# The prompt's expert units placed by a second table, of the room VectorE leaves at each dense point of the sample, instead of by the points' durations

### What does this kernel compute?

```python
proj = h @ lp['w_in']                                   # cq, ckv, kr, hy_in, gates
attn = _mla_attend(qn, qr, kn, kr_keys, v)              # 8 heads, 4 blocks of 128 queries in the sample
for o in range(HY_ORDER):                               # two long convolutions, through a spectrum
    y = parts[o + 1] * _bidir_long_conv(y, filt[:, o, 0], filt[:, o, 1], bias[o])
g_a, g_b = jnp.split(jax.nn.sigmoid(gates), 2, axis=-1)
merged = g_a * (attn @ lp['w_oa']) + g_b * (hy @ lp['w_ob'])
x = x + gate1 * (merged @ lp['w_out'])
# experts: 8 heads x 16 of 16384 neurons for each token, 128 in all
s = jnp.einsum('thpk,hpnk->thpn', (xt @ wq).reshape(T, P_HEADS, 2, KEY_HALF), sub_keys)
...
u = jnp.take(u_tab, i_i, axis=0)
a = jax.nn.gelu(jnp.einsum('td,thkd->thk', x_i, u))
return jnp.einsum('thk,thkd->td', a * g_i, jnp.take(v_tab, i_i, axis=0))
```

### Which lines change?

A second table, `room`, has one number for each dense point of the sample ahead of the query points: 2.7 for an attention head, 6 for a column of the Hyena input, 0 or 0.5 for the points at which u is transformed and multiplied and y transformed back, 18 for each gate point, 1.5 for an output piece, none for the second norm. `spread` now walks that table. The number of units, their order among themselves and every instruction stay as they are; only the dense point behind which each unit stands differs. `pace` stays in use for the number of points alone.

```diff
--- before.py
+++ after.py
@@ -111,6 +111,14 @@
                 at += [25] + [3.6] * 2 + [4, 7] + [3] * 4
         return at + [21 * k + 2] * 8 + [3.5] * (4 * nt) + [20] + [7.5 * k + 1] * 17
 
+    def room(self):
+
+        nt = self.nt
+        at = [6] + [8] * nt + [4] + [3] * nt + [4, 8] + [2.7] * (NH * nt) + [4] + [6] * 12
+        for o in (0, 1):
+            at += [3] + [2] * 4 + [2] + [0] * 4 + [0.5] * 4
+        return at + [18] * 8 + [1.5] * (4 * nt)
+
 
 GR = [Group("p"), Group("s")]
 DENSE = [(layer, g) for layer in range(DEPTH) for g in GR]
@@ -222,17 +230,18 @@
 SLOT, OCCUPIED = expert_slots()
 
 
-def spread(pace, first, steps, end):
-
-    order, done, at, whole = [], 0, 0.0, sum(pace[first:]) * end
-    for k, us in enumerate(pace):
+def spread(room, first, steps, points):
+
+    order, done, at, whole = [], 0, 0.0, sum(room[first:])
+    for k in range(points):
         order.append("D")
-        if k >= first:
-            at += us
-            while done < steps and (done + 0.5) * whole / steps <= at:
+        if first <= k < len(room):
+            at += room[k]
+            while done < steps and (done + 0.5) * whole / steps <= at + 1e-6:
                 order.append("E")
                 done += 1
-    return order + ["E"] * (steps - done)
+    assert done == steps
+    return order
 
 
 PIECES = 5
@@ -247,8 +256,7 @@
     for layer in range(DEPTH):
         pace = GR[1].pace()
         wq = len(pace) - (NHP + 1)
-        end = sum(pace[:wq]) / sum(pace)
-        order = spread(pace, 0 if layer else 5, UNITS * (PAIRS + 1), end - 0.005)
+        order = spread(GR[1].room(), 0 if layer else 5, UNITS * (PAIRS + 1), len(pace))
         if layer == 0:
             for k, n in ((4, 1), (3, 1), (2, 1), (1, 2)):
                 order[k:k] = ["R0"] * n
```

### What does the profiler show before the change?

One profiled execution on the slowest core, in us unless ns is written; L12 is line 12 of the kernel. 1 busy time (PEld: TensorE's weight loads), 2 busy tenths in 40 slices (PEclk: granted clock), 3 DMA queues, 4 the chain that ended last, 5 costly groups with the idle time before them and its releaser, 6 DMA issues. The chain is left out here.

```text
span 5206.9 us, 38457 instructions
## 1 busy us (share of the span) xinstructions
PE 3987.6 (77%) x12034; PEld 2046.9 (39%) x12034; DVE 3348.8 (64%) x8112; ACT 790.5 (15%) x2180; POOL 1755.2 (34%) x1444
## 2 busy tenths in 40 slices
PE   8778966989788766677665797698977777777777
PEld 3565633454333333234332463345433332333332
DVE  0247887678776666665667688756866666645554
ACT  1212411110111111111111241101011111111111
POOL 0102343331233344444343224433124343334433
PEclk9888988999999888889887898899988888888888
DMA  6345754655899999999997575555579999999998
GB/s 240 130 177 193 259 216 185 258 218 213 343 387 386 366 380 378 385 378 392 386 392 305 195 260 223 199 228 209 202 281 387 361 384 366 360 375 383 386 385 324
DMA packets 221271, 1571.98 MB, mean 302 GB/s; under 512 B 26273, under 2 KB 28610, under 8 KB 31628
## 3 DMA queue, kind: packets, MB, share of 16 engines
q0 software_dynamic: 184320, 1342.26, 66.0%
q1 hardware_dynamic: 36748, 227.27, 11.4%
HBM read 1566.52 MB, written 2.92 MB: 301 GB/s over the span
## 5 line engine op out<-in xcount | busy, mean ns | idle before, releaser
L1881 POOL DMA_INDIRECT sb_gbufs<-in_peer_uv,sb_idx x768 | 961.2, 1252 | 1930.9 <-PE ps L992 998.4
L992 PE MATMUL ps<-sb_gbufs,sb_dge 128*128 128x512 f32 x1856 | 998.3, 698 | 409.8 <-ACT sb_dge L1223 409.7
L992 PE MATMUL ps<-sb_arena,sb_dge 128*128 128x512 f32 x1856 | 931.4, 659 | 331.9 <-ACT sb_dge L1223 330.4
L1664 DVE CUSTOM_DVE_ANT_0 sb_gbufs<-sb_gbufs,sb_keep 128x1024 f32<-128x1024 f32 x512 | 620.3, 1225 | 505.3 <-DMA sb_gbufs<-in_peer_uv,sb_idx 503.8
L1664 DVE CUSTOM_DVE_ANT_0 sb_arena<-sb_arena,sb_keep 128x1024 f32<-128x1024 f32 x512 | 621.5, 1228 | 478.8 <-DMA sb_arena<-in_peer_uv,sb_idx 477.6
L1881 POOL DMA_INDIRECT sb_arena<-in_peer_uv,sb_idx x512 | 589.1, 1151 | 896.1 <-PE ps L992 857.8
L992 PEld LDWEIGHTS ps<-sb_gbufs,sb_dge 128*128 128x128 f32 x1856 | 407.8, 226 | 969.0 <-issue 538.3
L992 PEld LDWEIGHTS ps<-sb_arena,sb_dge 128*128 128x128 f32 x1856 | 382.7, 212 | 845.7 <-issue 453.0
L1218 ACT ACTIVATE sb_small<-sb_small 128x4 f32<-128x4 f32 x256 | 52.6, 205 | 2491.8 <-DVE sb_small L1675 2482.7
L1687 DVE SCALAR_TENSOR_TENSOR sb_eacc<-sb_gbufs,sb_small,sb_eacc 128x1024 f32<-128x1024 f32 x299 | 398.9, 1334 | 9.9 <-DVE sb_small L1698 0.8
L1664 DVE CUSTOM_DVE_ANT_0 sb_gbufs<-sb_gbufs,sb_h2p 128x1024 f32<-128x1024 f32 x256 | 324.4, 1285 | 42.3 <-DMA sb_gbufs<-in_peer_uv,sb_idx 42.3
(11 more groups left out here) (231 smaller groups left out, 4149.3 us busy)
## 6 DMA issues: line engine op xcount, KB each, us to landing
sb_ring<-in_w_ada SPq DMA_DIRECT2D x48, 1024.0 KB
sb_ring<-in_w_wq SPq DMA_DIRECT2D x32, 1024.0 KB
sb_ring<-in_w_hy SPq DMA_DIRECT2D x24, 1024.0 KB
sb_ring<-in_w_ga SPq DMA_DIRECT2D x16, 1024.0 KB
sb_ring<-in_w_gb SPq DMA_DIRECT2D x16, 1024.0 KB
sb_ring<-in_w_oab SPq DMA_DIRECT2D x16, 1024.0 KB
sb_ring<-in_w_out SPq DMA_DIRECT2D x14, 1024.0 KB
sb_gbufs<-in_peer_uv,sb_idx POOLq DMA_INDIRECT x768
```

The source lines that it names most:

```text
L992: q = pe.matmul(ps[:, c, :], dge[:, b, :], gbuf[b][:, D + c * 512:D + c * 512 + 512], start=(h == 0 and i == 0), stop=(h == HALVES - 1 and ...
L1664: dve.tensor_tensor_reduce(gbuf[b][:, 0:D], gbuf[b][:, 0:D], h2, 1.0, 0.0, ALU.mult, ALU.add, dots[:, q:q + 1]).then_inc(Z["ttr"], 1)
L1881: nc.gpsimd.indirect_dma_start(out=gbuf[b], out_offset=None, in_=I["peer_uv"], in_offset=bass.IndirectOffsetOnAxis(ap=idx[:, col:col + 1], ...
```

### How long did it take before?

| | before |
|---|---|
| time, median of 3 runs | 5203.25 us |
| span of the profiled execution | 5206.9 us |
| TensorE matmul, busy | 3987.6 us (77%) |
| VectorE, busy | 3348.8 us (64%) |
| GpSimd, busy | 1755.2 us (34%) |
| DMA | 1571.98 MB, 302 GB/s over the span |
| the share of layer 1's dense points in the span, about | 2840 to 3640 us |

### Did it help?

Run time went up by 0.6%.

The changed kernel took 5238.84 us, the median of 6 runs (5236.91 to 5244.9), against 5204.86 us before: a ratio of 1.006, 95% interval 1.0033 to 1.0086. The change made the kernel slower, by about 31 us by that ratio; the two medians lie 34.0 us apart. One of the six executions of the kernel before took 16744.37 us, for which nothing here shows a cause; without it their median is 5203.25 us. The span of the changed kernel's profiled execution is 5237.9 us, 31.0 more than before.

What follows compares the result with a forecast made beforehand. A unit was taken to cost time only where VectorE, working in order, sets the pace; the gates were taken as TensorE-bound. Terms -48 - 13 + 7 + 20 = -34 us, rounded to -31, gave 5172 us, range 5138 to 5200.

Steps and rivals of the forecast that it cites:

- The gates: Gate stages of both layers: TensorE-bound, so added units fit; weights that come late may cost 7 us over both layers.
- heads and columns: Attention heads and Hyena columns, both layers: 26 additional units, 36 us, find about half free and cost some 20 us.
- the spectra: Spectrum stages: 30 units less are 42 us of VectorE, partly beside transforms that run anyway; 24 us gained in each layer.
- the norms: Second norm and layer 1's first norms: together about 13 us gained.
- 28 units more are 39 us of VectorE and fit: Gates: 28 added units, 39 us of VectorE, fit a stage of some 170 us, VectorE being busy 16 of 25 us.
- half of 26 additional units: Heads and columns: about half of the added units' 36 us of VectorE finds free time; the cost is some 20 us.
- The 26 us for which the inverse transform waits on VectorE: Spectrum: the inverse transform waits 26 us for VectorE twice, cited beside VectorE 87% and TensorE 35% busy.
- The reversal named in the prediction: Heads and columns pay 1.4 us per added unit, gates wait, spectrum returns 20 us: about 5225 us; slower by over 0.2%: 0.09.

### Why was the prediction wrong?

Forecast were 5172 us, 0.6% faster; measured were 5238.84 us against 5204.86 us before, 0.6% slower (interval 0.33 to 0.86%).

**The main cause: layer 0's gates were overfilled.** The new table puts 12 expert units behind each gate point there, 96 instead of 63, and the stage from the first gate to the first output piece grew from 174.4 to 207.6 us, more than the 31 us by which the whole trace grew. TensorE needs 21.5 us for a gate point. VectorE, which works in order, needs for 12 units and its own dense work more than that, falls behind, and TensorE waits 19.9 us at the end of the stage for the last merged column, and another 10.6 us in two waits within it. Layer 1, with 11 units, lost 1.5 us. With one unit less behind each of layer 0's gate points, and all else as changed, the stage took 179.5 us; with 12 behind each of layer 1's, its stage took 205.4 us instead of 176.9. One unit in twelve decides over some 30 us of the stage. In the time it showed less clearly: the execution traced with one unit less took 5208.96 us, but the median of six was 5225.1 us, 14 us below the changed kernel and still 0.3% above the kernel before.

The gates are not the only term that missed. They were forecast at +7 us and measured at +34.7; heads and columns at +20 and +40.9; the spectra at -48 and -29.8. These misses are 28, 21 and 18 us; less 1 us of the norms they are the 66 us between the forecast's sum and the measured one.

**The step that failed: "28 units more are 39 us of VectorE and fit".** It took a unit at 1.4 us, from the durations of a dot and a value add, and subtracted VectorE's busy time from the stage. A unit beside the gates takes VectorE 1.94 us in layer 0: 1.53 us of instructions, the small ones included, and the rest waiting for its gather (36.8 us over 86 units). Eighty-six units inside the stage are 166 us, and VectorE's dense work with its own waits another 42: together the 208 us of the stage. VectorE is "busy" for only 140.0 of them, so its busy share of 67% looks like room that isn't there. The trace of the kernel before had it already: with 7 or 8 units a gate point a unit took 1.79 us there, and 12 at that price are 21.5 us, the whole of a gate point before any dense work. Moreover the gates were sized in layer 1, where the table gives 11 units; that layer 0, which starts five points later, gets 12, was noted and priced only for heads and columns. The 7 us themselves were meant for weights that come late; in layer 0's gates TensorE never waited for weights.

**Why a unit waits.** The prompt has four buffers. GpSimd issues a gather when a value add frees one, and five units pass before the dot that reads that buffer. Five units at 1.53 us are 7.7 us; the gather lands 8.9 us after its issue in this stage, by the median. The estimate from these is a wait of at least 1.2 us in every four units, 0.3 us a unit, where 0.43 was measured. As long as VectorE also waits for TensorE between units (37.1 us for the gate matmuls before, 18.9 after) part of the round trip is hidden: a unit waited 0.29 us for gathers in these gates before, and 0.12 in layer 1's; when the units stand close together it becomes part of their price. Halving the bytes of each of the prompt's gathers brought the round trip to 5.4 us and the stage to 179.8 us with VectorE's work unchanged; halving VectorE's work brought it to 184.9 us, and VectorE then waited 59.1 us for gathers. Either half removes most of the loss (27.8 and 22.7 of 33.2 us), so it is the sum of both that is too long. Each of these two is a single execution.

The Trainium skill, page "DMA: Bandwidth & Descriptors", section "Anatomy of one DMA", fits a DMA issued from GpSimd as 2.0 us and its bytes at 436 bytes a nanosecond. By that fit, as an estimate, 1 MB would take 4.4 us and half of it 3.2. The traces show 6.6 us for a gather beside the heads and 8.9 in the overfilled gates, 5.4 for half the bytes; the measurement decides, and it comes from gathers with up to three others and the weights in flight.

**Heads and columns: sized at half of the truth.** The prediction let half of 26 additional units find free time and charged 20 us for both layers. Measured are +26.1 us beside the heads and +14.7 us beside the columns. Beside the columns TensorE's matmuls take 93.2 us in both kernels, and the whole growth is one wait at the end of the stage, for the first input of the spectrum: from 13.1 to 19.0 us in layer 0 and from 8.9 to 17.7 in layer 1. The lines of layer 0, before and after, give the total, the number and the longest of these waits; the longest is the one at the end of the columns:

```profile
PE ps L861 <- POOL sb_arena L1810: 17.7, 2, 13.1
```

```profile
PE ps L869 <- POOL sb_arena L1818: 25.8, 2, 19.0
```

With VectorE's part of a unit halved the columns took 97.9 us, so here VectorE is the limit. Beside the heads of layer 0 VectorE was busy for 98.6 of 110.9 us before and 110.7 of 124.3 after: nine units more in the stage brought it 12.1 us of work, and the stage grew by 13.4. That VectorE was busy for 22.8 of 25 us and TensorE for 23.3 did not mean that either had slack; they alternate along a chain from score to maximum to exponential to transpose. TensorE's wait for the probabilities shows it, before and after:

```profile
PE ps L753 <- ACT sb_arena L1081: 7.0, 10, 1.3
```

```profile
PE ps L761 <- ACT sb_arena L1089: 15.9, 17, 4.2
```

That VectorE alone sets the pace of the heads is shown for layer 1 at most: with its part of a unit halved they fell from 117.4 to 108.1 us there, but only from 124.3 to 122.3 us in layer 0, where the matmuls then took 109.2 us at a granted clock of 0.85. What limits layer 0's heads besides VectorE stays open.

With the new table up to the columns alone, the kernel took 5221.74 us against 5206.04 us before, ratio 1.0033 (1.002 to 1.0046).

**The spectra: right in direction, too large.** Forecast were 24 us in each layer, measured 16.6 and 13.1. Layer 0's units there fell from 81 to 35 us of VectorE's time, but its dense work with its waits rose from 102 to 128 us. It now waits longer for TensorE's inverse transform (before, then after, in two lines each: L1486 is L1494):

```profile
DVE sb_arena L1486 <- PE ps L894: 5.1, 1, 5.1
...
DVE sb_keep L1486 <- PE ps L894: 3.8, 1, 3.8
```

```profile
DVE sb_arena L1494 <- PE ps L902: 13.6, 4, 6.7
...
DVE sb_keep L1494 <- PE ps L902: 10.4, 3, 6.0
```

The wait went from 8.9 to 24.0 us: the units beside the inverse transform had been free, and taking them away bought little. The 26 us for which the inverse transform waits on VectorE, read as the price of the units, is still 23.3 us for each spectrum after, because it is mostly the dense products themselves:

```profile
PE ps L902 <- DVE sb_arena L1457: 46.6, 2, 23.3
```

Of the 16.6 us that layer 0's spectra gave back, 5.4 are the inverse transform's wait (52.0 to 46.6 us for both spectra) and 4.6 are faster matmuls (111.6 to 107.1 us, at a granted clock of 0.80 for 0.77). With VectorE's part of a unit halved on top, the spectra took 162.2 us: hardly anything that is left depends on the units.

**Norms.** Forecast -13 us, measured -14.3 us with the output pieces. This term held.

The sum by stages is -14.3 - 29.8 + 40.9 + 34.7 = +31.5 us, with -0.5 us outside of them, against the forecast's -13 - 48 + 20 + 7 = -34. The reversal named in the prediction, that heads and columns pay in full, the gates wait for gathers and weights and the spectrum gives back only 20 us, at 5225 us, is in the main what happened, without the wait for weights, with 29.8 us given back, and 14 us slower still; all outcomes slower by over 0.2% together were given a chance of 0.09.

Left open are why 13 units a point cost no more than 12 (206.1 us in layer 0), how much of the wide spread with 11 units comes from the gates, and what holds layer 0's heads.

### What carries over to other kernels?

Price filler work by what it occupies in the stage that it moves into, waits for its data included, and not by the duration of its instructions: compare the round trip of its loads with the time between the release of a buffer and its next use, once the filler stands close together. Room is counted per point and per instance of the stage, since one unit in twelve over the limit cost about 30 us, while with eleven the stage grew by 1.5 to 5 us. Work taken from a chain of dependent steps gives back only what stood on the chain; what stood beside another engine's transform was free already.

### What did the runs show of the hardware?

- A gather of 8 KB for each of 128 partitions lands 6.6 us after its issue beside the heads (before) and 8.9 us in the densest gates, by the medians; the traffic there is 283 GB/s as a mean of the stage, with stretches of 25 us at up to 359. With 4 KB it was 5.0 and 5.4 us.
- TensorE's granted clock was 1.00 of full speed in the gates as long as it had no long gaps, and 0.93 to 0.94 as the mean of each gate stage with the long wait at its end; the matmul time of layer 0's stage rose from 172.2 to 177.0 us. Within the wait of 19.9 us it was 0.50 (from 1085 to 1095 us). The 32 matmuls that open a gate point took 13.9 to 14.0 us, and 15.67 and 16.79 us behind waits of 4.9 and 5.7 us.
